# Decoder trunk on eight cores: 14 of 16 output-projection chunks as pairs of chunks by seven products of halves

**Profiler page.** One profiled execution on the slowest core, in us unless ns is written; L12 is line 12 of the kernel. 1 busy time (PEld: TensorE's weight loads), 2 busy tenths in 40 slices (PEclk: granted clock), 3 DMA queues, 4 the chain that ended last, 5 costly groups with the idle time before them and its releaser, 6 DMA issues.

```text
span 2952.4 us, 55827 instructions; the slowest of 8 cores (2949.4 to 2952.4 us)
## 1 busy us (share of the span) xinstructions
PE 2861.7 (97%) x20812; PEld 1950.5 (66%) x20832; DVE 1905.5 (65%) x2284; ACT 950.8 (32%) x1604; POOL 310.5 (11%) x590
## 2 busy tenths in 40 slices
PE   5999999899999999999989999998999999999998
PEld 2555555577767777767745555556776777777655
DVE  4886434988853588885558653378887447888313
ACT  4212123244510245533322212234443104444103
POOL 0000000111111111111100000001111111111000
PEclk8999999999999999999999999999999999999999
DMA  8543596355579855559875348844555886554763
GB/s 212 115 92 70 128 212 123 60 77 80 98 138 185 132 83 76 77 106 179 173 143 119 61 85 195 171 81 62 87 78 110 181 166 97 78 86 68 189 124 131
DMA packets 144757, 349.08 MB, mean 118 GB/s; under 512 B 19844, under 2 KB 48380, under 8 KB 143100
## 3 DMA queue, kind: packets, MB, share of 16 engines
q0 software_dynamic: 85152, 191.14, 45.4%
q1 hardware_dynamic: 49872, 145.68, 16.2%
q10 hardware_dynamic: 9468, 8.68, 1.2%
HBM read 461.07 MB, written 64.94 MB: 178 GB/s over the span
## 4 chain that ended last, share of the span: by engine, by line
PE 87%; DVE 5%; issue 4%; DMA 2%; ACT 1%; SPq 1%; DVEq 0%; ACTq 0%
PE ps L769 36%; PE ps L684 18%; PE ps L830 15%; PE ps L952 9%; PE ps L822 6%; PE ps L745 1%; DVE sb_ar L1320 1%; PE ps L998 1%; DMA sb_mix<-xT 1%; DVE sb_big L1353 1%; DVE sb_ar L1696 1%; DMA sb_ar<-st_cconv 1%; SPq L487 1%; PE ps L991 1%; DVE sb_big L1358 0%
## 5 line engine op out<-in xcount | busy, mean ns | idle before, releaser
L769 PE MATMUL ps<-sb_big,sb_ws 128*128 128x293 bf16 x4992 | 674.2, 289 | 0.2 <-DVE sb_ar L1696 0.2
L1320 DVE SCALAR_TENSOR_TENSOR sb_ar<-sb_ar,sb_vecs 128x1040 f32<-128x1040 f32 (+1 forms) x752 | 570.8, 821 | 31.2 <-ACT sb_ar L1097 16.4
L769 PEld LDWEIGHTS ps<-sb_big,sb_ws 128*128 128x128 bf16 x4992 | 488.6, 98 | 148.6 <-issue 0.8
L684 PE MATMUL ps<-sb_big,sb_wr 128*128 128x390 bf16 (+6 forms) x3157 | 543.4, 331 | 5.3 <-DVE sb_ar L1602 2.0
L769 PE MATMUL ps<-sb_big,sb_wr 128*128 128x293 bf16 x3744 | 517.6, 290 | 13.2 <-DVE sb_big L1358 13.2
L684 PEld LDWEIGHTS ps<-sb_big,sb_wr 128*128 128x128 bf16 x3168 | 303.0, 98 | 230.6 <-issue 13.1
L769 PEld LDWEIGHTS ps<-sb_big,sb_wr 128*128 128x128 bf16 x3744 | 367.5, 98 | 125.6 <-issue 13.9
L617 POOL DMA_DIRECT2D sb_wr<-w_up x332 | 175.3, 532 | 1131.8 <-PE ps L769 828.1
L1103 ACT ACTIVATE sb_ar<-ps 128x586 f32<-128x586 f32 x234 | 154.3, 659 | 367.3 <-PE ps L769 279.6
L1097 ACT ACTIVATE sb_ar<-sb_ar,sb_vecs 128x1040 f32<-128x1040 f32 (+1 forms) x188 | 218.4, 1162 | 138.8 <-DVE sb_ar L1696 71.4
L952 PE MATMUL ps<-sb_mix,sb_wr 128*128 128x390 bf16 x1536 | 255.9, 328 | 0.0
(11 more groups left out here) (143 smaller groups left out, 2770.5 us busy)
## 6 DMA issues: line engine op xcount, KB each, us to landing
sb_wr<-w_up POOLq DMA_DIRECT2D x312, 256.0 KB, 5.7
sb_wr<-w_in POOLq DMA_DIRECT2D x68, 512.0 KB, 6.2
sb_hR<-xres SPq DMA_DIRECT2D x48, 585.0 KB, 8.7
xres<-sb_hR SPq DMA_DIRECT2D x48, 585.0 KB, 8.1
xres<-sb_big SPq DMA_DIRECT2D x32, 585.0 KB, 10.4
sb_big<-xres SPq DMA_DIRECT2D x30, 585.0 KB, 16.9
sb_wr<-w_out POOLq DMA_DIRECT2D x32, 512.0 KB, 10.0
sb_wr<-w_down POOLq DMA_DIRECT2D x56, 192.0 KB, 6.8
```

The lines of the kernel that those rows point to most:

```text
L684: ins = pe.matmul(ps[:, p0:p0 + n], lhsT=wr[:, first + k, :], rhs=src[:, k, c0:c0 + n], start=(k == 0), stop=(k == 15))
L769: ins = pe.matmul(ps[:, p0:p0 + HC // 2], lhsT=lhsT[:, k, :], rhs=rhs[:, k, c0:c0 + HC // 2], start=start and k == 0, stop=k == 7, skip_gr ...
L1320: v.scalar_tensor_tensor(out=d, in0=ext[:, at[t]:at[t] + dn], scalar=V((wname, t), ci), in1=d, op0=MUL, op1=ADD).then_inc(*dve_done.hit("c ...
```

**Starting point.**

- median of 3 runs: 2952.14 us (2951.33 to 3080.07)
- the profiled execution: 2953.92 us, span 2952.4 us
- PE busy: 2861.7 us (97%), x20812
- DVE busy: 1905.5 us (65%)
- ACT busy: 950.8 us (32%)
- chain that ended last, PE's share: 87%; the O matmuls (L952) 9%
- O: L952 MATMUL 128x390, x1536: 255.9 us busy, no idle time before them
- DVE L1430, PSUM added to a half of a half tile, 128x293: 459 ns each
- DVE L1330, PSUM added to a whole x tile, 128x1170: 1377 ns each

**Computes.**

```python
D_MODEL, DEPTH, D_FF = 2048, 2, 5632

def hybrid_layer(x, ...):
    h = rmsnorm(x, norm1_g)
    proj = jnp.einsum('btd,de->bte', h, w_in)            # (B, T, 4352)
    ...                                                   # pooling, short conv, Conformer conv
    mix = jnp.concatenate([y_pool, y_sconv, y_cconv], axis=-1)           # (B, T, 2048)
    x = x + jnp.einsum('btd,de->bte', mix, w_out)        # the output projection
    h2 = rmsnorm(x, norm2_g)
    up = jnp.einsum('btd,df->btf', h2, w_up)
    up_c, new_ffn = causal_dwconv(st_ffn, up, ffn_conv_w)
    act = jax.nn.silu(up_c[..., :D_FF]) * up_c[..., D_FF:]
    x = x + jnp.einsum('btf,fd->btd', act, w_down)
    return x, ...
```

**Modification.** Chunks 0 and 1 of O stay as they are, but in two PSUM tiles at fixed places. Chunks 2 to 15 go in seven pairs: two chunks of output, two halves of k (8 k-tiles each) and two halves of the columns (585) by seven products of 8 k-tiles, with the code that D's pairs had, now shared (`pair_...`, with `ph` = ("O", l) or ("D", l, part)). The rows of w_out are put in the order of the mix slots on the host. x's tiles in O are 8 in place of 14, and T sums of mix take the freed room. Three further edits: PE waits for each T sum of h where a product first reads it; the transposes of a convolution state come after A in place of before it (from the second head on); the first loads of x wait for the fourth before them, and weight loads 2 to 4 for x tiles 9, 13 and 15 (before: 5, 10, 15).

```diff
@@ PE, output projection
-            for dc in range(16):
+            for dc in range(2):
                 key = ("O", l, dc)
                 first = landed(*key)
-                ps = tile(key, (dve_done, ("ev",) + key))
+                ps = side_tile(key, dc, (dve_done, ("ev",) + key))
...
+            all_pairs(("O", l))
@@ PE, one pair (all_pairs: first, late of the pair before, middle)
+            pair_first(ph, 2)
+            pair_middle(ph, 2)
+            for dc in range(4, 16, 2):
+                pair_first(ph, dc)
+                pair_late(ph, dc - 2)
+                pair_middle(ph, dc)
+            pair_late(ph, 14)
...
+        def pair_middle(ph, dc):
+            c, p7, p2, rest = dpairs(dc)
+            pe.wait_ge(*dve_done.at("S3", *ph, dc))
...
+            pair_product("P7", ph, dc, pair(p7), sums_of(ph, S3), rows_of(act_sum(ph, 1)), True)
...
+            pe.wait_ge(*dve_done.at("S2", *ph, dc))
+            pe.wait_ge(*act_done.at("s", *ph, dc))
...
+            pair_product("P6", ph, dc, pair(c), sums_of(ph, S2), rows_of(act_sum(ph, 0)), False)
...
+            pair_product("P2", ph, dc, pair(p2), vq(ph, dc, 0, 1), rows_of(act_quarter(ph, 1, 0)), True)
...
+            pe.wait_ge(*act_done.at("u", *ph, dc))
...
+            pair_product("P5", ph, dc, pair(c), sums_of(ph, S1), rows_of(act_quarter(ph, 0, 1)), False)
@@ ScalarE
-            for dc in range(16):
-                act.wait_ge(*dve_done.at("ev", "O", l, dc))
-                x_done(2 * l + 1, dc, "n2g", x_tile(("O", l), dc), hB[:, dc, :], tb1)
+            def outputs_done(dc0):
+                for dc in (dc0, dc0 + 1):
+                    act.wait_ge(*dve_done.at("ev", "O", l, dc))
+                    x_done(2 * l + 1, dc, "n2g", x_tile(("O", l), dc), hB[:, dc, :], tb1)
+            pair_copies(("O", l), outputs_done)
...
+        def pair_copies(ph, done):
+            s_room, u_room, v_room = sums_room(ph)
             for dc in range(2, 16, 2):
                 if dc > 2:
+                    act.wait_ge(*dve_done.at("xC11", *ph, dc - 2))
+                pair_copy("s", "P1", ph, dc, s_room)
                 if dc > 2:
+                    act.wait_ge(*dve_done.at("ev", *ph, dc - 1))
                 done(dc - 2)
+                pair_copy("u", "P6", ph, dc, u_room)
                 if dc > 2:
+                    act.wait_ge(*dve_done.at("xC22", *ph, dc - 2))
+                pair_copy("v", "P5", ph, dc, v_room)
             done(14)
@@ VectorE, one pair (pair_add): sums of PSUM and the copies, into x; then the next pair's S
+            add(s_room, p2, s_room).then_inc(*dve_done.hit("pC11", *ph, dc))
+            into(x1, 0, s_room).then_inc(*dve_done.hit("xC11", *ph, dc))
+            add(v_room, p7, v_room).then_inc(*dve_done.hit("pC22", *ph, dc))
+            into(x2, 1, v_room).then_inc(*dve_done.hit("xC22", *ph, dc))
             if dc < 14:
+                pair_sums(ph, dc + 2)
...
             d = x1[:, HD:2 * HD]
+            add(d, c, d).then_inc(*dve_done.hit("ev", *ph, dc))
             if norm is not None:
                 square_add(norm, dc - 1, tb1[:, 0:W])
+            v.wait_ge(*pe_done.at("R21" if ph[0] == "D" else "P4", *ph, dc))
+            v.wait_ge(*act_done.at("u", *ph, dc))
+            add(u_room, p7, u_room).then_inc(*dve_done.hit("pC21", *ph, dc))
+            into(x2, 0, u_room).then_inc(*dve_done.hit("ev", *ph, dc + 1))
             if norm is not None:
                 square_add(norm, dc, tb1[:, 0:W])
@@ VectorE, h's T sums beside the first weight sums of W
                     if f == NPLAIN - 1 and side == 0:
-                        some(24)
+                        some(24 - 6 - given[0])
                         weight_sums(l, NPLAIN)
+                        some(6)
@@ PE, ahead of W and inside its first feature
-                if part == 0:
-                    pe.wait_ge(*dve_done.at("T", l))
+            if f == NPLAIN:
+                pe.wait_ge(*dve_done.at("T3", l, 4))
@@ PE, input projection
-                if i > 0:
-                    state_T(("cs", l, i))
                 proj(("A", l, i), LO_GLU[l])
+                state_T(("cs", l, i))
@@ SyncE and GpSimd, the start
+            elif dc > 3:
+                sp.wait_ge(*x_in[dc - 4].at("start"))
...
-                pool.wait_ge(*x_in[5 * n - 5].at("start"))
+                pool.wait_ge(*x_in[(9, 13, 15)[n - 2]].at("start"))
```

More of the change, by code:

```diff
@@ L367, in w_cols, with extent, pair_loads @@
         return wd[l, col0 // 128, :, row0:row0 + nk * 128]
+    def extent(ph):
+        if ph[0] == "O":
+            return 0, 16, 16
+        return DOWNS[ph[1]][ph[2]] + (SEVEN[ph[1]][ph[2]],)
+    def pair_loads(ph, wd):
+        l, (f0, nf, ks) = ph[1], extent(ph)
+        out = []
+        for dc in range(2 if ks else 16):
+            out.append(((*ph, dc), w_cols(wd, l, f0 * 128, nf, dc * 128), nf, None))
+        for dc in range(2 if ks else 16, 16, 2):
+            for side, kh, freed in ((0, 0, "P6"), (1, 0, "P7"), (1, 1, "P4"), (0, 1, "P3")):
+                out.append((("V", *ph, dc, side, kh), w_cols(wd, l, (f0 + kh * ks // 2) * 128, ks // 2, (dc + side) * 128), ks // 2, (freed, *ph, dc)))
+            for side, freed in ((1, "R21"), (0, "R12")) if nf > ks else ():
+                out.append((("V", *ph, dc, side, 2), w_cols(wd, l, (f0 + ks) * 128, nf - ks, (dc + side) * 128), nf - ks, (freed, *ph, dc)))
+        return out
     loads = []
@@ L389, in _emit @@
                         loads.append((("W", l, f, side, kh), w_cols(w_up_d, l, kh * 1024, 8, side * D_FF + f * 128), 8, (freed, l, f)))
[L390 to L400, removed]
+            loads += pair_loads(("D", l, part), w_down_d)
     place = weight_ring([(key, nk, freed or key) for key, _, nk, freed in loads])
@@ L409, in flat, with vq, act_quarter, act_sum @@
         return w.rearrange("p a b -> p (a b)")
-    def vq(l, part, dc, side, kh):
-        first = place[("V", l, part, dc, side, kh)][0]
-        n = SEVEN[l][part] // 2 if kh < 2 else DOWNS[l][part][1] - SEVEN[l][part]
+    def vq(ph, dc, side, kh):
+        f0, nf, ks = extent(ph)
+        first = place[("V", *ph, dc, side, kh)][0]
+        n = ks // 2 if kh < 2 else nf - ks
         return wr[:, first:first + n, :]
-    def act_quarter(l, part, kh, half):
-        n = SEVEN[l][part] // 2
+    def act_quarter(ph, kh, half):
+        n = extent(ph)[2] // 2
         return mixR[:, kh * n * W:(kh + 1) * n * W].rearrange("p (a b) -> p a b", b=W)[:, :, half * HD:half * HD + HD]
-    def act_sum(l, part, j):
-        n = SEVEN[l][part] // 2
-        room = arB if part == 0 else big[:, 16 * T:]
+    def act_sum(ph, j):
+        n = extent(ph)[2] // 2
+        room = big[:, 0:3 * 8 * (HD + 1)] if ph[0] == "O" else arB if ph[2] == 0 else big[:, 16 * T:]
         return room[:, j * n * (HD + 1):(j + 1) * n * (HD + 1)].rearrange("p (a b) -> p a b", b=HD + 1)[:, :, 0:HD]
-    def act_rest(l, part, half):
-        f0, nf = DOWNS[l][part]
-        return [act_slot(f)[:, half * HD:half * HD + HD] for f in range(f0 + SEVEN[l][part], f0 + nf)]
+    def act_rest(ph, half):
+        f0, nf, ks = extent(ph)
+        return [act_slot(f)[:, half * HD:half * HD + HD] for f in range(f0 + ks, f0 + nf)]
     def halves_of(ps):
         return ((ps[:, 0:H0], 0, H0), (ps[:, 512:512 + HD - H0], H0, HD - H0))
+    def sums_room(ph):
+        return sD, uD, tb0[:, 0:HD] if ph[0] == "O" else vD
+    def before_pairs(ph):
+        if ph[0] == "O":
+            return [pe_done.at("B", ph[1], 5)] * 3
+        f = UPS[ph[2]][1] - 1
+        return [pe_done.at(name, ph[1], f) for name in ("P5", "P3", "P4")]
     def dpairs(dc):
@@ L516, in x_pairs @@
         def x_pairs(phase, norm):
+            ahead = 8 if phase[0] == "O" else 4
             for dc in range(0, 16, 2):
@@ L525, in x_pairs @@
                             sp.wait_ge(*act_done.at("h", norm, k))
-                        x_load(phase, k + 4)
-        def x_stream(phase, norm):
-            ahead = 14 if phase[0] == "O" else 4
-            for dc in range(16):
[L532 to L537, removed]
+                        x_load(phase, k + ahead)
         for l in range(DEPTH):
@@ L561, in _ @@
             sp.wait_ge(*pe_done.at("B", l, 5))
-            for dc in range(5, 14):
+            for dc in range(5, 8):
                 x_load(("O", l), dc)
@@ L824, in down, with pair_product @@
             ins.then_inc(*pe_done.hit(*key))
-        def down_product(name, l, part, dc, ps, lhsT, rhs, start):
+        def pair_product(name, ph, dc, ps, lhsT, rhs, start):
             for k in range(len(rhs)):
@@ L849, in down_middle, with rows_of, sums_of, pair_first @@
-        def down_middle(l, part, dc):
-            n = SEVEN[l][part] // 2
+            if rhs:
+                ins.then_inc(*pe_done.hit(name, *ph, dc))
+        def rows_of(a):
+            return [a[:, k, :] for k in range(a.shape[1])]
+        def sums_of(ph, S):
```

(139 more changed lines are left out.)

139 lines of the change are left out of this document (40 added, 99 removed).

**After the run.** New time over old: 1.0104, so slower.

The changed kernel takes 2982.55 us (median of three runs, 2981.94 to 2983.16) against 2952.14 us: the ratio is 1.0104, 95% interval 1.0087 to 1.0121. In some runs of each kernel one die or one pair of cores took longer than the others at a lower clock; the medians here leave these runs out. The kernel is 30.4 us slower, and the time lies above the range of the prediction. The profiled execution took 2982.55 us, its span is 2981.0 us.

What follows compares the result with a forecast made beforehand. The prediction took PE to bound the kernel in O, so fewer matmul columns count only while nothing else ends last. Its terms: 2952 + 12 (O) - 5 (T waits) - 1 (transposes and start) = 2958 us, range 2930 to 2971.

Steps and rivals of the forecast that it cites:

- That a pair's round is held by the copy u: In O, P5 waits for ScalarE's copy u behind both x_done: a round of 16.8 us against 16.0 before.
- O's term of +12 us: Output projection, both layers: slower rounds, first-tile wait (1.6) and U's PSUM wait (1.4 a layer) lose about 12 us.
- The split waits for h's T sums, -5 us: At the first W products: of 13.2 us of PE waits some 2.4 a layer come back, -5 in the sum.
- The state's transposes behind A and the start, -1 us together: Convolution state's transposes and first loads: they give 1 or 2 us, entered as -1 in the sum.
- The other side: In O, ScalarE's copy u is in time, all pairs run at 14.0 us, about 2926 us; no separate chance given.

**Why the prediction was wrong.**

The forecast was 6 us slower, made of +12 for the output projection (O), -5 for the split waits and -1 for transposes and start; 30.4 were measured. The two profiled executions differ by 28.6 us, of which +20.4 lie in O, +4.5 in U and W, where the split waits act, and +3.5 in transposes and start.

The main cause of the 30.4 us is the output projection in pairs: with its chunks plain again and all else kept, the kernel took 18.4 us less (2964.1 in place of 2982.55). The pairs are slow because PE waits, ahead of the product P5, for a short copy of ScalarE (the copy u) that stands in its queue behind the squaring and scaling of both finished x tiles: with the copy between the two, O fell from 137.3 and 137.1 us to 118.8 and 117.7, and the kernel by 29 us. With the transposes of a convolution's old state put back ahead of the projection A the kernel took 12.6 us less, 10.2 of it in the input projections, and with the single wait for h's T sums put back 3.8. The earlier start gives about 5.8 us; it was not run alone.

- **That a pair's round is held by the copy u: right.** The prediction laid VectorE's line, both `x_done`, the copy and P5 end to end and came to 16.8 us a round against 16.0 before (its terms as printed, 9.4, 4.5, 0.7 and 2.0, add up to 16.6). A round with a full-speed P5 measured 16.55 to 16.6, with 9.2 for VectorE's line, and PE waited for the copy 12 times, 26.8 us in all. Moving one copy took these waits away, so it is their cause.
- **O's term of +12 us: mis-sized, it is +20.4.** The step that failed is that a wait costs only its own length: the sum has no term for the clock. In six of the 12 rounds the granted clock fell towards 0.50 (0.53 to 0.61 in the mean of the product) when PE had idled 2.2 to 2.5 us, and P5 took 3.45 to 3.83 us in place of 2.17, 9.3 us together. With the waits gone no P5 was slow. A smaller missing term is the last pair of each layer, where PE waits 0.96 us for the copy v, as no other product stands between P5 and P3; the round, 0.2 us shorter than forecast, takes some 3 us back. The Trainium skill says of the clock (Perfetto Trace Analysis, Matmul Optimizations) that the matmul engine scales its power with its use, so that "it's important that matmuls execute back-to-back in batches"; the trace agrees in part, with 2.17 us in a row of products and up to 3.83 after a wait, but 57 of the 96 P5 on all cores ran at 2.17 behind a wait too.
- **The split waits for h's T sums, -5 us: the wrong way, +4.** PE waited 13.2 us ahead of the first W products, and the prediction took back 2.4 a layer, from when the weight sums would be made. The first product, P1, did start 6.7 us sooner in each layer. But P6 waits for ScalarE's copy of P1, which stands behind VectorE's last plain eviction; in layer 1 P7 waits for that eviction itself, 8.7 us, since it takes the same PSUM banks; and two products ran at the lower clock in place of one. Only the first of the waits behind the removed one was followed.
- **The state's transposes behind A and the start, -1 us together: it came to +3.5.** The prediction named nothing that the transposes would newly collide with. The transposes of the state and of two tails (the last columns, on their way out) share two PSUM banks, and ScalarE's emptying of one stands between two tails: 12 waits of up to 0.8 us, 8.7 us in all, which were 1.1 us in two waits before. That the term as a whole missed by no more is luck: the start was better than forecast, 56.5 to 50.7 us, and hid more than half of it.
- **The other side, "all pairs at 14.0 us, 2926 us": the pace was nearly reached, the time not.** (The prediction's own terms give 2918 us for it, or 2922 with its waits at both ends of O.) With the copy moved a round took 14.2 us and O 118, but the kernel 2952 to 2956, for the other losses stayed, and a third of O's gain went to a new wait: VectorE's first quarter of h waits for all stores of x, and these took 19.7 us in place of 8.8 in layer 0 (19.0 in place of 10.7 in layer 1), with the DMA engines busy 0.99 of the stage (0.86 before the copy moved). With that quarter made last the kernel took 2944.4 us, ratio to the kernel before 0.9975 (0.9963 to 0.9986), still with the transposes and split waits in it. The Trainium skill (DMA: Bandwidth & Descriptors, Issuing engines are not separate DMA queues) says that transfers started by different engines run on the same 16 DMA engines and interleave; that fits stores of x that slow down beside w_out's loads, though no run here took those loads away.

What stays open: why some waits bring the clock down and others of equal length do not (of 67 waits of 2.23 or 2.24 us on the eight cores, 26 did), why the stores of x slow down, and which edit of the first loads gives the 5.8 us.

**What to carry to other kernels.**

When a scheme is taken from a long stage to a shorter one, lay the queue of every engine along one round, for each short copy that PE waits for: work ahead of it that the long round hid is then the bound, and moving one instruction may be worth more than the products saved. Price each gap in PE with the clock it may cost behind it, and a removed or split wait by the next two waits behind it, those for PSUM banks among them. A stage made faster passes the same bytes in less time, so look for who waits for its last store.

**What the runs showed of the hardware.**

- Gaps of 1.9 to 2.6 us in an else full stream of matmuls slowed the 16 matmuls behind them in 39 of 96 cases on eight cores, to 2.9 to 3.8 us in place of 2.17; the first half of one such product had a granted clock of 0.50, and the product took 3.65 us from start to start in place of 2.01. None of 16 gaps of 0.96 us did so; a gap of 4.6 us did, for a product of 4.08 us.
- Products of 16 matmuls of 293 columns ran at 2.01 us from start to start, 0.126 us a matmul, the pace of the down projection's pairs, whether the weights came as loaded or from VectorE's sums.
- The same 585 KB stores of x landed after 8.8 us (median) with the DMA engines busy 0.86 of the window and after 19.7 us at 0.99, at nearly the same rate of bytes (177 and 184 GB/s); in layer 1 after 10.7 us at 0.88 and 19.0 us at 1.00 (176 and 191 GB/s).
